# Input and response tables of a recurrent layer made in one loop over group blocks

### Which function is being tuned?

```python
def s5_mixer(h, lam_re, lam_im, log_dt, b_re, b_im, c_re, c_im, d_skip, w_glu):
    ...
    bb_r = coef_r[:, :, None] * br - coef_i[:, :, None] * bi
    bb_i = coef_r[:, :, None] * bi + coef_i[:, :, None] * br
    ...
    def chunk_step(carry, u_c):
        sr0, si0 = carry
        bu_r = jnp.einsum('blgi,gpi->blgp', u_c, bb_r)
        bu_i = jnp.einsum('blgi,gpi->blgp', u_c, bb_i)
        _, _, sr, si = lax.associative_scan(_complex_combine, (ar_full, ai_full, bu_r, bu_i), axis=1)
        sr = sr + pw_r * sr0[:, None] - pw_i * si0[:, None]
        si = si + pw_r * si0[:, None] + pw_i * sr0[:, None]
        y = jnp.einsum('blgp,gip->blgi', sr, cr) - jnp.einsum('blgp,gip->blgi', si, ci)
        return (sr[:, -1], si[:, -1]), y
    ...
    y = ys.transpose(1, 0, 2, 3, 4).reshape(Bsz, S, D) + d_skip.astype(f32) * h.astype(f32)
    g = jax.nn.gelu(y).astype(h.dtype)
    z = jnp.dot(g, w_glu)
```

### Which lines change?

Products and responses of a block of groups are made in one loop on VectorE, each block's products ahead of its responses, with one product buffer and one `wint` buffer in place of two. TensorE interleaves transposes, taps and chunk sums. Taps go to banks 4 and 5 in turn, sums to 6 and 7; turned sums lie in banks (0, 2, 4, 6) and (1, 3, 5, 7), and `sums` has a buffer of its own. TensorE turns the first two quarters of the sums before it makes the last block's taps. The decay table is filled by ScalarE. The skip weights arrive as a diagonal from the host, without a select on GpSimd. The rotary angles and their sines move from the middle of the recurrent layer to the start of the feed-forward stage, the phase subtraction and its sines to before the tables, and some constants of GpSimd to another place in its order. The two first weight pieces of the projection are loaded right after the last taps, and ScalarE splits both after the last scan.

```diff
@@ -116,8 +116,10 @@
           a.pop("s5_c_re")[0].transpose(2, 0, 1), a.pop("s5_c_im")[0].transpose(2, 0, 1)]
     a["lam"] = np.tile(np.stack(lam, 1), (2, 1, 1))
     a["bc"] = np.tile(np.stack([k[:, turned] for k in bc], 1), (2, 1, 1, 1))
-    skip = a.pop("s5_d")[0].reshape(G, 1, CH)[turned]
-    a["skip"] = np.concatenate([skip, skip], 1)
+    skip = a.pop("s5_d")[0].reshape(G, CH)[turned]
+    a["skip"] = np.zeros((2 * CH, G, 2 * CH), skip.dtype)
+    for row in range(2 * CH):
+        a["skip"][row, :, row] = skip[:, row % CH]
     return a
...
@@ -221,15 +225,15 @@
         swap = s5["swap"]
         dI = view(s5["dI"], 0, G, 2 * CH)
         bstk = view(s5["bstk"], 0, G, 3 * CH)
-        sums = view(s5["bstk"], 0, NK, 192)
+        sums = view(front, 0, NK, 192)
         ca = view(s5["ca"], 0, G, STEP + 1, CH)
         br, bi, cr, ci = (view(s5["bc"], 1024 * k, G, CH) for k in range(4))
-        decay = view(s5["bc"], 2048, G, NC)
+        decay = view(s5["bc"], 0, G, NC)
         cos_c, sin_c = view(s5["cos"], 0, G, NC), view(s5["sin"], 0, G, NC)
         ang, angx, mag = (view(s5["wint"], 576 * k, NPOW, G) for k in range(3))
         ctmp = [s5["wint"][:, 1728 + 1152 * k:1728 + 1152 * (k + 1)] for k in range(2)]
-        wint = [[view(s5["wint"], 2048 * k + 1024 * part, GB, P) for part in range(2)] for k in range(2)]
-        prod = [[view(s5["prod"], 2048 * k + 1024 * part, GB, STEP, CH) for part in range(2)] for k in range(2)]
+        wint = [view(s5["wint"], 1024 * part, GB, P) for part in range(2)]
+        prod = [view(s5["prod"], 1024 * part, GB, STEP, CH) for part in range(2)]
         vtok = view(s5["prod"], 0, STEP, DQ)
         vgrp = view(s5["sprev"], 0, NK, STEP, CH)
         xx, yy = (view(s5["prod"], 2048 + 576 * k, NPOW, G) for k in range(2))
...
@@ -349,8 +356,7 @@
             sp.dma_start(x[:], a["x"].rearrange("b (t p) d -> p (b t) d", p=P)).then_inc(sem("x_in"), 16)
             sp.dma_start(gain_a[:], a["norms"][0, 0:1, :].broadcast_to([P, D])).then_inc(sem("gain_a_in"), 16)
             sp.dma_start(s5["bc"][:], a["bc"].rearrange("p k g i -> p (k g i)")).then_inc(sem("bc_in"), 16)
-            sp.dma_start(s5["dI"][0:2 * CH], a["skip"].rearrange("g o i -> (g o i)")
-                         .rearrange("(o n) -> o n", o=1).broadcast_to([2 * CH, 2 * D])).then_inc(sem("skip_in"), 16)
+            sp.dma_start(s5["dI"][0:2 * CH], a["skip"].rearrange("r g i -> r (g i)")).then_inc(sem("skip_in"), 16)
             sp.dma_start(posi[:], a["positions"]).then_inc(sem("pos_in"), 16)
             sp.dma_start(gcol[:], a["norm_cols"]).then_inc(sem("const_in"), 16)
             sp.dma_start(kvcol[:], a["kv_norm"]).then_inc(sem("const_in"), 16)
@@ -399,9 +405,8 @@
             sp.wait_ge(sem("taps_made"), 4)
-            glu(0)
-            sp.wait_ge(sem("sums_T"), 4)
-            glu(1)
+            for n in range(2):
+                glu(n)
             sp.wait_ge(sem("y_made"), 4)
             for n in range(2, len(GLU_ORDER)):
                 glu(n)
@@ -448,6 +453,7 @@
             chain(nc.gpsimd.memset(const[:, 4:5], -ROUND))
             nc.gpsimd.iota(powers[:], [[1, NPOW]], base=0, channel_multiplier=0,
                            allow_small_or_imprecise_dtypes=True).then_inc(sem("iotas"), 1)
+            nc.gpsimd.memset(s5["bstk"][:], 0.0).then_inc(sem("bstk_zero"), 1)
             pool.wait_ge(sem("iotas"), 1)
             for col, (at_re, at_im) in enumerate(((0.25, 0.0), (0.5, 0.25), (1.0, -1.0), (-CYCLE, CYCLE))):
                 chain(nc.gpsimd.memset(halves[:, col:col + 1], at_im))
...
@@ -480,10 +483,8 @@
                                     pattern=[[-1, P]], channel_multiplier=1).then_inc(sem("masks_ready"), 1)
-            pool.wait_ge(sem("skip_in"), 16)
-            rows = dI[0:2 * CH]
-            nc.gpsimd.affine_select(out=rows, in_=rows, compare_op=ALU.is_equal, fill=0.0, base=0,
-                                    pattern=[[0, G], [-1, 2 * CH]], channel_multiplier=1).then_inc(sem("dI_ready"), 1)
+            for k in range(HALF):
+                nc.gpsimd.memset(freq[:, k:k + 1], INV_FREQ[k]).then_inc(sem("iotas"), 1)
             def gain(buf, name, row, after, count=NT):
@@ -631,23 +632,21 @@
             nc.scalar.activation(cos_c, cos_c, ACT.Identity, bias=const[:, 4:5]).then_inc(sem("phi_rounded"), 1)
             nc.scalar.activation(toep, const[:, 2:3].rearrange("p (g m) -> p g m", g=1).broadcast_to([P, G, P]),
                                  ACT.Copy).then_inc(sem("toep_zero"), 1)
+            trig(sin_c, sin_c, cos_c, cos_c, CYCLE, "phi_ready", "turn_ready", halves[:, 3:4])
             act.wait_ge(sem("v_in"), 16 * 8)
             nc.scalar.activation(vgrp.rearrange("p k l i -> p l k i"),
                                  vtok.rearrange("p l (k i) -> p l k i", i=CH), ACT.Copy).then_inc(sem("v_grouped"), 1)
             act.wait_ge(sem("u_transposed"), 1)
             nc.scalar.activation(s5["useq"][:], ps[:, 4:8, :].rearrange("p b n -> p (b n)"), ACT.Copy)\
                 .then_inc(sem("useq_ready"), 1)
-            for b in range(4):
-                if b == 1:
-                    trig(sin_c, sin_c, cos_c, cos_c, CYCLE, "phi_ready", "turn_ready", halves[:, 3:4])
-                act.wait_ge(sem("taps_made"), b + 1)
-                nc.scalar.activation(taps[:, 4 * b:4 * b + 4, :], ps[:, b, :].rearrange("p (k n) -> p k n", n=P),
-                                     ACT.Copy).then_inc(sem("taps_copied"), 1)
-            trig(rope_sin[:], rope_sin[:], rope_cos[:], rope_tmp[:], 1.0, "rope_ready", "rope_done")
+            def copy_taps(j):
+                act.wait_ge(sem("taps_made"), j + 1)
+                nc.scalar.activation(taps[:, 4 * j:4 * j + 4, :], ps[:, 4 + j % 2, :]
+                                     .rearrange("p (k n) -> p k n", n=P), ACT.Copy).then_inc(sem("taps_copied"), 1)
             def sums_of(j):
                 act.wait_ge(sem("chunk_sums"), 2 * (j + 1))
-                src = ps[:, 4 + j, :].rearrange("p (k n) -> p k n", n=P)
+                src = ps[:, 6 + j % 2, :].rearrange("p (k n) -> p k n", n=P)
                 nc.scalar.activation(sums[:, 4 * j:4 * j + 4, 0:P], src, ACT.Copy).then_inc(sem("sums_copied"), 1)
                 nc.scalar.activation(sums[:, 4 * j:4 * j + 4, P:192], src[:, :, 0:64], ACT.Copy)\
                     .then_inc(sem("sums_copied"), 1)
@@ -655,22 +654,28 @@
             for b in range(NB):
                 for part in range(2):
                     act.wait_ge(sem("ba_transposed"), 2 * b + part + 1)
-                    if b >= 2 and part == 0:
-                        act.wait_ge(sem("chunk_sums"), b - 1)
-                    nc.scalar.activation(wint[b % 2][part], ps[:, 2 * part:2 * part + 2, :]
+                    if b >= 1 and part == 0:
+                        act.wait_ge(sem("chunk_sums"), b)
+                    nc.scalar.activation(wint[part], ps[:, 2 * part:2 * part + 2, :]
                                          .rearrange("p b (g m) -> p (b g) m", m=P), ACT.Copy)\
                         .then_inc(sem("wint_ready"), 1)
-                if b >= 3 and b % 2:
-                    sums_of((b - 3) // 2)
+                if b >= 2 and b % 2 == 0:
+                    sums_of(b // 2 - 1)
+                    copy_taps(b // 2 - 1)
+            act.wait_ge(sem("product"), 2 * NB)
+            act.wait_ge(sem("m8_ready"), 1)
+            chain(nc.scalar.activation(decay, bcast_last(chunk_decay, NC), ACT.Copy))
+            nc.scalar.activation(decay[:, :, 0:1], const[:, 2:3].rearrange("p (g m) -> p g m", g=1)
+                                 .broadcast_to([P, G, 1]), ACT.Copy).then_inc(sem("decay_ready"), 1)
             sums_of(3)
+            copy_taps(3)
             nc.scalar.activation(scratch[:], const[:, 0:1], ACT.Gelu_apprx_tanh)
-            pieces.upto(GLU0 + 1)
             act.wait_ge(sem("scanned"), 4)
             pieces.upto(GLU0 + 2)
             for j in range(4):
                 act.wait_ge(sem("y_made"), j + 1)
                 nc.scalar.activation(ytok[:, :, 64 * j:64 * j + 64].rearrange("p l (k i) -> p l k i", i=CH),
-                                     ps[:, 4 + j, :].rearrange("p (k l i) -> p l k i", l=STEP, i=CH), ACT.Copy)\
+                                     ps[:, TURNED[j], :].rearrange("p (k l i) -> p l k i", l=STEP, i=CH), ACT.Copy)\
                     .then_inc(sem("y_copied"), 1)
             for h in range(2):
                 act.wait_ge(sem("y_transposed"), h + 1)
@@ -708,6 +713,7 @@
             high_by_tile("ffn", "added_0")
             root()
             pieces.upto(FFN0 + SPLIT)
+            trig(rope_sin[:], rope_sin[:], rope_cos[:], rope_tmp[:], 1.0, "rope_ready", "rope_done")
             act.wait_ge(sem("rstd_ready"), 1)
             swiglu(0, 0, pieces, FFN_ORDER, FFN0, FULL + 1, NT, range(FULL + 1), scaled=True)
             load_root_table()
@@ -909,7 +915,7 @@
             lr, li, dt = (lam[:, k, :] for k in range(3))
```

(129 more changed lines are left out.)

### What did one profiled run look like?

One profiled execution on the slowest core, in us unless ns is written; L12 is line 12 of the kernel. 1 busy time (PEld: TensorE's weight loads), 2 busy tenths in 40 slices (PEclk: granted clock), 3 DMA queues, 4 the chain that ended last, 5 costly groups with the idle time before them and its releaser, 6 DMA issues.

```text
span 1651.5 us, 21015 instructions
## 1 busy us (share of the span) xinstructions
PE 1555.5 (94%) x8052; PEld 1286.6 (78%) x8053; DVE 1217.8 (74%) x1002; ACT 981.4 (59%) x821; POOL 14.1 (1%) x53
## 2 busy tenths in 40 slices
PE   0689999999989999999999999999999999999996
PEld 0467788878878888888888888888888888888884
DVE  8975654457645554447888888888888888888886
ACT  5355544456545334336776776776776776776774
POOL 2000000000000000000000000000000000000000
PEclk9989999999989999999999999999999999999998
DMA  5229455654423555656998998998998998998991
GB/s 125 52 65 350 160 191 178 201 181 148 147 101 100 193 179 179 202 180 209 379 373 309 372 378 307 371 377 307 371 379 308 368 377 316 360 377 318 366 379 43
DMA packets 189476, 424.38 MB, mean 257 GB/s; under 512 B 14016, under 2 KB 19264, under 8 KB 189248
## 3 DMA queue, kind: packets, MB, share of 16 engines
q1 hardware_dynamic: 188688, 420.94, 72.4%
q0 software_dynamic: 720, 2.62, 0.4%
HBM read 418.82 MB, written 1.05 MB: 254 GB/s over the span
## 4 chain that ended last, share of the span: by engine, by line
PE 87%; DVE 9%; ACT 2%; issue 2%; POOL 0%; DVEq 0%; ACTq 0%; POOLq 0%
PE ps L1391 27%; PE ps L1393 27%; PE ps L1392 27%; PE ps L1423 2%; PE ps L1537 1%; PE ps L1832 1%; DVE low L1046 1%; PE ps L1756 1%; DVE s_ca L992 1%; DVE s_wint L991 1%; DVE s_ca L990 1%; ACT high L548 1%; PE ps L1526 0%; ACT mix L779 0%; PE ps L1794 0%
## 5 line engine op out<-in xcount | busy, mean ns | idle before, releaser
L1046 DVE TENSOR_TENSOR low<-raw,high 128x2048 fp32r<-128x2048 f32 x381 | 869.7, 2291 | 291.9 <-ACT high L548 291.9
L548 ACT ACTIVATE high<-raw 128x2048 fp32r<-128x2048 f32 x381 | 730.3, 1917 | 325.3 <-PE ps L1393 310.7
L1391 PE MATMUL ps<-high,xT_hi 128*128 128x512 f32 x1376 | 544.8, 396 | 6.6 <-DVE xT_lo L1126 2.7
L1393 PE MATMUL ps<-high,xT_lo 128*128 128x512 f32 x1376 | 537.4, 391 | 0.0
L1392 PE MATMUL ps<-low,xT_hi 128*128 128x512 f32 x1376 | 536.4, 390 | 0.0
L1391 PEld LDWEIGHTS ps<-high,xT_hi 128*128 128x128 f32 x1376 | 259.0, 188 | 61.7 <-issue 7.2
L1393 PEld LDWEIGHTS ps<-high,xT_lo 128*128 128x128 f32 x1376 | 258.8, 188 | 55.3
L1392 PEld LDWEIGHTS ps<-low,xT_hi 128*128 128x128 f32 x1376 | 259.2, 188 | 51.5
L1391 PE MATMUL ps<-high,hidT_hi 128*128 128x512 f32 x592 | 232.1, 392 | 2.6 <-DVE hidT_lo L1071 2.6
L1393 PE MATMUL ps<-high,hidT_lo 128*128 128x512 f32 x592 | 231.1, 390 | 0.0
L1392 PE MATMUL ps<-low,hidT_hi 128*128 128x512 f32 x592 | 231.1, 390 | 0.0
(11 more groups left out here) (305 smaller groups left out, 871.1 us busy)
## 6 DMA issues: line engine op xcount, KB each, us to landing
raw<-in_moe_w SPq DMA_DIRECT2D x336, 1024.0 KB, 5.7
raw<-in_ffn_w SPq DMA_DIRECT2D x31, 1024.0 KB, 5.1
raw<-in_s_w_glu SPq DMA_DIRECT2D x8, 1024.0 KB, 10.0
raw<-in_w_kv SPq DMA_DIRECT2D x8, 1024.0 KB, 5.0
raw<-in_w_q SPq DMA_DIRECT2D x4, 1024.0 KB, 5.0
raw<-in_w_o SPq DMA_DIRECT2D x4, 1024.0 KB, 5.0
s_bc<-in_bc SPq DMA_DIRECT2D x1, 2048.0 KB, 12.0
raw<-in_ffn_w SPq DMA_DIRECT2D x4, 512.0 KB, 4.4
```

The costliest lines, as they stand in the source:

```text
L548: last = nc.scalar.activation(high[:, n % SPLIT, :], raw[:, n % RING, :], ACT.Copy)
L1046: last = TT(low[:, n % SPLIT, :], raw[:, n % RING, :], high[:, n % SPLIT, :].bitcast(F32), ALU.subtract)
L1391: mm(out, left[0], right[0], start=first, stop=False)
L1393: return mm(out, left[1], right[0], start=False, stop=last)
```

### How long did it take before?

| | |
|---|---|
| median of 3 runs | 1655.3 us (1653.4 to 1655.36) |
| profiled execution, its own time | 1653.83 us |
| span of the profiled execution | 1651.5 us |
| TensorE busy | 1555.5 us (94%) |
| VectorE busy | 1217.8 us (74%) |
| ScalarE busy | 981.4 us (59%) |
| GpSimd busy | 14.1 us (1%) |
| mean granted TensorE clock | 0.99 |

### What happened to the run time?

Run time went down by 0.8%.

| | before | after |
|---|---|---|
| median | 1654.97 us (1653.4 to 1655.36, 4 runs) | 1641.17 us (1639.66 to 1643.84, 4 runs) |
| ratio | | 0.992, 95% interval 0.9903 to 0.9937 |
| profiled execution, its own time | 1653.83 us | 1643.84 us |
| span of the profiled execution | 1651.5 us | 1641.7 us |
| VectorE busy | 1217.8 us | 1212.1 us |

The change made the kernel 13.8 us faster.

The account below looks back on a forecast made before the run. It took VectorE and its waits to set the order in the recurrent layer. Scans 12 us earlier, not all kept because of the late Toeplitz table, left 7.8 us won; with rotary work costing perhaps 0.5 us, 1648.0 us, range 1643.5 to 1652.5.

Parts of the forecast that it names:

- That the loop hides TensorE and ScalarE under VectorE: Recurrent layer: one loop of products (19.6 us) and responses (35.1 less 1.4 us) on VectorE, scans starting near 90.7 us.
- Its rival, that TensorE can't keep up: Recurrent loop: TensorE's interleaved work lags VectorE and late transfers delay the first weight pieces, 1659 us; chance of slower 0.04.
- 19.6 us of products that it put behind the last tap copy: Recurrent layer before: VectorE works on products for 16 x 1.222 = 19.6 of the 27 us since the last tap copy.
- The earlier start, put at 0.7 us: Start of the recurrent layer: VectorE's loop begins an estimated 0.7 us earlier than 36.9 us.
- That part of the gain goes back to the late Toeplitz transfers: After the scans: second 16 transfers wait for the last taps, table whole near 107.7 us, 4 us after the scans.
- The first weight pieces, issued behind these transfers, came just in time: After the Toeplitz transfers: the first weight pieces, issued behind them, should just arrive in time.
- The rotary work, put at 0.5 us in the feed-forward stage: Feed-forward stage: the rotary work costs perhaps 0.5 us there.

### Why was the prediction wrong?

**The outcome and its main cause.** The kernel went from 1654.97 to 1641.17 us, 13.8 us less; the forecast was 7.3 us less, 1648.0 us (1643.5 to 1652.5). Most of it is the one loop: VectorE no longer stands still between the response table and the scans. Before, it was idle for 10.5 of the 30.7 us between them, waiting for transposes, copies and chunk sums; in the one loop it works 37.79 of 38 us. With the loop alone (GpSimd, the first wait and the rotary work as before) the kernel took 1644.11 us against 1653.76, 9.65 us less. The rest is an earlier start, of which the forecast had only 0.7 us: with only GpSimd's memset, select and constants and VectorE's first wait changed, the kernel took 1649.8 us, 4.0 less.

**That the loop hides TensorE and ScalarE under VectorE: right.** The forecast had the loop take 51.1 us (without the phase subtraction, 2.2 us, that now runs ahead of it), from 16 products at 1.222 us and the responses as they were. It took 50.3 (33.96 to 84.27 us). Its rival, that TensorE can't keep up, did not come: TensorE was busy for 29.45 of 38 us at the full clock, and VectorE waited for it 0.43 us in the whole loop. One reading in the forecast was off, and its sum does not use it: of the 19.6 us of products that it put behind the last tap copy (75.2 us), some 3 us ran ahead of that copy, from 72.0 us on.

**The earlier start, put at 0.7 us: the step that failed.** It was 5.0 us (the small operations ahead of the tables ended at 15.55 instead of 20.55 us). The forecast took only the wait for the constants of GpSimd from it (VectorE starts at 3.14 instead of 3.78 us). It did not ask why one instruction on 128x64 elements took 2.77 us and another 2.37 when their neighbours take 0.2, although both stand in the chain of waits of the kernel before. Each lay beside a long GpSimd instruction and ended with it. The memset now runs before VectorE comes to that form, and the select is gone. Put back, the two instructions made VectorE's two long again, 2.77 and 2.37 us, the scans came at 88.98 us instead of 85.14, and the time was 1644.76 us. Of the 5.5 us by which the scans came earlier than forecast (85.14 against 90.7), 4.3 are this step; the rest is a loop 0.8 us shorter and turned sums that were ready 0.87 us after it, not 1.2.

**That part of the gain goes back to the late Toeplitz transfers: right in kind, too large in size.** The forecast had the last taps copied 5.2 us after the loop and the table whole 13 us later, so VectorE would wait 4.2 us. The copy ended 3.75 us after the loop, at 88.02 us, and the transfers took 11.8 us to 99.83 us: 16 issues at 0.61 us each, back to back, as the chain of waits of the kernel after names them (start us, length us, what), and 1.96 us for the last to land.

```profile
...
87.42 0.61 ACT s_sprev L644
88.05 0.58 SPq L381
88.67 0.61 SPq L381
...
97.21 0.62 SPq L381
97.87 1.96 DMA s_toep<-s_sprev
99.87 3.42 PE ps L1571 x64
...
106.41 1.01 PE ps L1571 x32
107.42 3.49 PE ps L1587 x128
...
```

VectorE waited 2.04 us. The first weight pieces, issued behind these transfers, came just in time, as forecast: VectorE made their low parts from 108.3 us, right behind its second pass. The forecast had missed that TensorE waits for the table too, 7.1 us from 92.8 us: its products with the table (own chunk) now stand behind it, and the output products end at 110.9 us, 2.6 us after VectorE's second pass, where before they ended 1.4 us after it. This is 1 us: the lead over the kernel before falls from 15.5 us at the end of the second pass to 14.6 at the residual's update. It is not only the wait: while TensorE stood idle its granted clock fell to the lower level (0.50, 1.2 GHz) at about 96 us, and came back at about 103. The first 64 of these products took 3.42 us at it; at the full clock 32 take 1.01 us, so 1.4 us went to the clock. The busy times of the kernel after (stretch, length, busy time of TensorE, its weight loads, VectorE, ScalarE and GpSimd, granted clock, DMA share, GB/s):

```profile
...
99.80:108.00 8.20, 8.13 (x160) 5.98 (x164) 7.75 (x13) 2.11 (x2) 0.00 (x0) 0.81 0.79 258
...
```

The three other kernels with the loop show the same (3.64 us for these 64 products). Before, the clock was low there too (0.81 from 115.6 to 124 us), but VectorE, busy with the two weight splits until 128.2 us, did not have to wait for what TensorE had lost.

**The rotary work, put at 0.5 us in the feed-forward stage: mis-sized.** ScalarE waits 3.96 us for the angles with the next weight piece behind them, and TensorE then waits 1.24 us for that piece. With the rotary work back in the loop the stage took 194.4 us instead of 195.7, 1.3 us less. Before the change it took 193.6; the 0.8 us between goes with a lower clock at the start of the stage (0.76 from 164 to 171 us in the kernel after), which is there with the rotary work in either place. With it back in the loop the scans come 1.6 us later, and the kernel takes 1640.95 us, the same as with the whole change: moving it brought nothing that four executions can tell.

**The sum.** Forecast: 12.0 us won at the scans, less 4.2 for the late table, less 0.5 for the rotary work, 7.3 us. Read from the traces: 17.5 at the scans, less 2.0 (VectorE's wait for the table), 1.0 (TensorE's), 1.2 (rotary work) and 0.9 (mostly the lower clock at the start of the feed-forward stage), 12.5 us; the medians give 13.8. Against the forecast the scans brought 5.5 us more, of which 4.3 are the start, and the Toeplitz wait took 2.2 less, while TensorE's share of that wait (1.0), the rotary work (0.7 more) and the clock (0.9) took some of it back.

### What carries over to other kernels?

When neighbours of one form differ tenfold in time, look at the other engines at that moment before pricing a change: a long GpSimd instruction on nobody's path can hold VectorE on everybody's. Moving one such instruction by 4 us and making the result of another on the host, with a first wait 0.6 us shorter, were together worth 4 us here. When two loops are run one after the other on the busiest engine, and the second waits for others, interleaving them pays up to that wait; what is fed by the last step of the interleaved loop (here 16 small transfers at 0.61 us of issue each) becomes the next limit, and TensorE, idle in front of it, started again at the lower clock here (1.4 us). Small work moved to a later stage isn't free when it stands in the queue of an engine that prepares weights there.

### What did the runs show of the hardware?

GpSimd and VectorE held one another up, each for as long as the other's instruction ran. A tensor-scalar operation of VectorE on 128x64 elements took 2.77 us beside a memset of 2.65 us, in all three traces where they met, and 0.19 or 0.20 us in the three where they did not. A tensor-tensor operation took 2.37 us beside the select in the same three traces, and 0.21 or 0.22 us without it. The Trainium skill, SBUF — State Buffer, "SBUF: two separate sides", says that the two engines share a port pair as "an exclusive lock, not a bandwidth split", taken by VectorE in a 2-port perf mode, or with two SBUF inputs against a GpSimd operation that reads SBUF. The traces agree with the part on two inputs. A tensor-tensor operation with two inputs that ran beside the memset, which reads nothing, took 0.76 us at 3.40 us in the kernel after and was not held; the select reads SBUF and held one with two inputs. The one that the memset held has one tensor input, which fits the other part, but no trace names the perf mode that an instruction ran in. VectorE's timeline of the kernel after:

```profile
...
3.40 0.76 DVE L920 TENSOR_TENSOR s_wint<-small,powers 128x576 f32<-128x576 f32 x1
...
5.92 0.76 DVE L925 TENSOR_TENSOR s_wint<-small,powers 128x576 f32<-128x576 f32 x1
...
```

GpSimd's timeline of the same execution:

```profile
...
1.34 2.65 POOL L456 MEMSET s_bstk<- 128x3072 f32 x1
...
5.96 0.88 POOL L465 TENSOR_SCALAR_AFFINE_SELECT ident<-ident 128x128 f32<-128x128 f32 x1 [0.15 <-POOL ident L464]
...
```

And of the kernel before:

```profile
...
3.96 0.29 POOL L461 TENSOR_SCALAR_AFFINE_SELECT ident<-ident 128x128 f32<-128x128 f32 x1 [0.15 <-POOL ident L460]
...
```

It goes the other way as well: this small select on GpSimd took 0.88 us where an operation of VectorE with two inputs had started just ahead of it (5.92 to 6.68 us), and 0.29 us in the kernel before. The large select shows it too. It took 3.97, 3.79 and 4.34 us in the three traces that have it, but each time VectorE was in a two-input operation of 2.29 us when it started (14.54 to 16.83 us in the kernel before), and from the end of that operation to its own end it took 2.2 us in all three. So VectorE first held the select, and the select then held VectorE's next instruction. Spans on GpSimd are rough, and the record of the held tensor-scalar operation starts 0.07 us ahead of the memset's, so these records do not settle which of those two came first. That it is this lock, and not another common part of the two engines, was not isolated; that the hold comes and goes with the GpSimd instruction was.
